# Cache compression in 48 parts inside one prompt attention phase, decode attention behind it

**Profile.** How to read it: one execution, slowest core, us unless ns; L and a number is a source line. 1 busy time by engine, 2 the same in 40 slices (tenths; PEclk the granted TensorE clock), 3 DMA queues, 4 the chain that set the end, 5 groups by cost and what they waited for, 6 DMA issues and landing times. The chain is left out here.

```text
span 2405.4 us, 37489 instructions
## 1 busy us (share of the span) xinstructions
PE 2023.9 (84%) x13405; PEld 1877.1 (78%) x13405; DVE 971.0 (40%) x2083; ACT 674.7 (28%) x1404; POOL 49.5 (2%) x89
## 2 busy tenths in 40 slices
PE   3987989885999677746786399999999999999895
PEld 3966878674999566625665299999999999999885
DVE  6214733216322255545554244333233322335645
ACT  4212501302223244413443333321011110213432
POOL 2000000000000000000001000000000000000000
PEclk9988999896999799978989599999999999999998
DMA  3110022314222111021111211111111111111112
GB/s 110 35 35 1 0 79 61 114 59 128 78 80 81 38 49 48 13 63 40 49 36 49 104 51 35 52 44 44 44 44 52 44 44 44 44 39 40 53 42 81
DMA packets 116351, 129.14 MB, mean 54 GB/s; under 512 B 16321, under 2 KB 96090, under 8 KB 115434
## 3 DMA queue, kind: packets, MB, share of 16 engines
q1 hardware_dynamic: 107674, 119.62, 15.9%
q10 hardware_dynamic: 8592, 8.42, 1.0%
HBM read 118.75 MB, written 13.44 MB: 55 GB/s over the span
## 5 line engine op out<-in xcount | busy, mean ns | idle before, releaser
L313 PE MATMUL banks<-normed_high,dense_high 128*128 128x344 f32 x1248 | 401.7, 322 | 18.1 <-DVE ple_result L2270 11.2
L314 PE MATMUL banks<-normed_low,dense_high 128*128 128x344 f32 x1248 | 399.6, 320 | 0.0
L315 PE MATMUL banks<-normed_high,dense_low 128*128 128x344 f32 x1248 | 399.4, 320 | 0.0
L313 PE MATMUL banks<-xn_high,dense_high 128*128 128x344 f32 x720 | 232.9, 323 | 33.6 <-DVE dense_low L305 25.3
L313 PEld LDWEIGHTS banks<-normed_high,dense_high 128*128 128x128 f32 x1248 | 235.3, 189 | 21.0 <-DVE ple_result L2270 13.3
L295 ACT ACTIVATE dense_high<-dense_raw 128x1024 fp32r<-128x1024 f32 (+1 forms) x92 | 90.3, 981 | 548.2 <-PE banks L315 493.3
L314 PEld LDWEIGHTS banks<-normed_low,dense_high 128*128 128x128 f32 x1248 | 235.2, 188 | 0.2
L315 PEld LDWEIGHTS banks<-normed_high,dense_low 128*128 128x128 f32 x1248 | 235.4, 189 | 0.0
L315 PE MATMUL banks<-xn_high,dense_low 128*128 128x344 f32 x720 | 231.6, 322 | 0.0
L314 PE MATMUL banks<-xn_low,dense_high 128*128 128x344 f32 x720 | 231.5, 322 | 0.0
L1406 PE MATMUL banks<-identity_sb,probs 128*128 128x128 f32 x528 | 92.0, 303 | 99.2 <-ACT probs L1463 69.5
(11 more groups left out here) (363 smaller groups left out, 3684.4 us busy)
## 6 DMA issues: line engine op xcount, KB each, us to landing
dense_raw<-in_w_gate_up SPq DMA_DIRECT2D x44, 512.0 KB, 3.6
cache_rows<-in_cache_cmp SPq DMA_DIRECT2D x256, 64.0 KB, 1.8
dense_raw<-in_w_down SPq DMA_DIRECT2D x16, 512.0 KB, 3.5
x_chunk<-in_x SPq DMA_DIRECT2D x8, 516.0 KB, 3.8
h<-in_x ACTq DMA_DIRECT2D x1, 4128.0 KB, 13.7
out_y<-result SPq DMA_DIRECT2D x8, 516.0 KB, 3.0
recurrent_raw<-in_w_feature SPq DMA_DIRECT2D x8, 512.0 KB, 3.5
query_raw<-in_w_feature SPq DMA_DIRECT2D x8, 512.0 KB, 3.6
```

The source lines that it names most:

```text
L313: self.nc.tensor.matmul(out, self.high[:, s, k], high[:, k, cols(g)], start=k == 0, stop=False)
L314: self.nc.tensor.matmul(out, self.high[:, s, k], low[:, k, cols(g)], start=False, stop=False)
L315: last = self.nc.tensor.matmul(out, self.low[:, s, k], high[:, k, cols(g)], start=False, stop=k == n - 1)
```

**Old kernel.**

- time, median of three: 2412.78 us
- profiled execution, own time: 2407.19 us
- its span: 2405.4 us
- TensorE busy: 2023.9 us, 84%
- VectorE busy: 971.0 us, 40%
- ScalarE busy: 674.7 us, 28%
- mean granted TensorE clock: 0.932
- compress_cache matmuls: 602 to 804 us
- prompt attention, first and second part: 824 to 1038 us, 1095 to 1300 us

**Task.**

```python
def compress_kv(kv, pos, w1, w2):
    n_half = L // CMP_STRIDE
    halves = kv[:, :n_half * CMP_STRIDE].reshape(B, n_half, CMP_STRIDE, 2, N_KV_HEADS, HEAD_DIM)
    h_lo = jnp.einsum('bnschd,csdf->bnchf', halves + posh[0][:, :, None, :], w1h[:, 0])
    h_hi = jnp.einsum('bnschd,csdf->bnchf', halves + posh[1][:, :, None, :], w1h[:, 1])
    hid = jax.nn.silu(h_lo[:, :-1] + h_hi[:, 1:])
    return jnp.einsum('bnchf,cfd->bnchd', hid, w2)
...
    kv_blocks = compress_kv(kvc_all, cmp_pos, cmp_w1, cmp_w2)
    o_cmp, p_cmp = compressed_attention(q_a, kv_blocks, qpos)
    top_idx, sel_ok = select_blocks(p_cmp, qpos, kvs_all.shape[1])
    o_slc = selected_attention(q_a, kvs_all, top_idx, sel_ok, qpos)
    o_win = window_attention(q_a, kv_ext, win_kpos, qpos, win_prefix.shape[1])
    o_nsa = (gate_a[:, :, 0] * o_cmp + gate_a[:, :, 1] * o_slc + gate_a[:, :, 2] * o_win)
```

**Modification.** The cache is compressed in 16 steps (8 rows of keys, then 8 of values), each in three parts, one part at the head of each of the first 48 of 64 attention units. The two attention phases are one, its tiles in another order, and silu is built from tanh. Decode scores and values follow it. Pages go through four small buffers, four pages each; the split rows lie where the gated rows (`gate_b`) and `v_hg` were, and `gate_b` goes to DRAM and comes back in `decode_values`. The value product has one bank in place of two, and bank 7 takes all of the compression.

```diff
+VALUES_EARLY = 5
...
+CHUNK = 4
+QUADS = PAGES // CHUNK
...
+def load_four(sp, m, first, target, source, arrived):
+    registers = m.page_registers
+    if not registers:
+        registers += [sp.alloc_register(f"page_{k}") for k in range(CHUNK)]
+    sp.load(registers, m.table[0:1, bass.ds(first, CHUNK)])
+    for k, register in enumerate(registers):
+        page = page_number(sp, register)
+        sp.dma_start(target(k), source(page)).then_inc(arrived, 16)
+def load_raw(sp, m, i):
+    h, q = i // QUADS, i % QUADS
+    c, n = h // DEC, h % DEC
+    load_four(sp, m, n * PAGES + q * CHUNK, lambda k: m.raw[q][:, k // 2, (k % 2) * P:(k % 2 + 1) * P],
+              lambda page: m.dram["cache_cmp"][bass.ds(page, 1), c].rearrange("a p f -> p (a f)"), m.page_in[q])
+def load_slot_part(sp, m, cache, b, slot, q, arrived):
+    load_four(sp, m, b * PAGES + q * CHUNK,
+              lambda k: slot[:, 2 * q + k // 2, (k % 2) * P:(k % 2 + 1) * P],
+              lambda page: cache[bass.ds(page, 1)].rearrange("a p f -> p (a f)"), arrived)
+def load_slot(sp, m, cache, b, slot, arrived):
+    for q in range(QUADS):
+        load_slot_part(sp, m, cache, b, slot, q, arrived)
...
+            sp.dma_start(m.dram["gated"], m.gate_b[:]).then_inc(gate_saved, 16)
+            for q in range(QUADS):
+                load_raw(sp, m, q)
+            sp.wait_ge(gate_saved, 16)
...
-def compress_cache(nc, m):
...
-        for i in range(QT):
+        for i in (7, 0, 6, 1, 5, 2, 4, 3):
+            first = max(0, i - WINDOW // P)
             units.append((g, i, "slc", 0, i + 1))
-            o = QT - 1 - i
-            first = max(0, o - WINDOW // P)
-            units.append((g, o, "near", first, o + 1 - first))
+            units.append((g, i, "near", first, i + 1 - first))
...
-def prompt_attention(nc, m, part, cache):
+def attend_and_compress(nc, m):
...
+        def step_of(u):
+            return u // 3, u % 3
+        def chunks_of(u):
+            h, r = step_of(u)
+            if h + 1 >= STEPS:
+                return []
+            return [QUADS * (h + 1) + q for q in ((0, 1), (2,), (3,))[r]]
+        def rows_of_step(part, h):
+            return part[h % 2]
...
-            for b in range(DEC - 1):
-                load_pages(sp, m, cache, b, m.slots[b], pages_in)
-            sp.wait_ge(pages_in, 16 * PAGES * (DEC - 1))
+            for i in range(QUADS, QUADS * STEPS):
+                sp.wait_ge(chunk_split, i - QUADS + 1)
+                load_raw(sp, m, i)
+                j = i - QUADS * (DEC + 2)
+                if 0 <= j < 4 * QUADS:
+                    if j == 0:
+                        sp.wait_ge(filled, 3 * DEC)
+                    load_slot_part(sp, m, m.dram["slc_k"], j // QUADS, m.key_slots[j // QUADS], j % QUADS, keys_in)
+            sp.wait_ge(filled, 3 * STEPS)
+            for b in range(4, DEC):
+                load_slot(sp, m, m.dram["slc_k"], b, m.key_slots[b], keys_in)
+            for b in range(VALUES_EARLY):
+                load_slot(sp, m, m.dram["slc_v"], b, m.value_slots[b], values_in)
+            sp.wait_ge(keys_in, 16 * PAGES * DEC)
+            sp.wait_ge(values_in, 16 * PAGES * VALUES_EARLY)
...
+            compressed = m.bank[7]
+            def group(h, f, l, parts):
+                c = h // DEC
+                out = compressed[:, l * 256:l * 256 + width].rearrange("p (a x) -> p a x", a=PAGES)
+                high, low = (rows_of_step(part, h) for part in (m.rows_high, m.rows_low))
+                for s in parts:
+                    moving = [part[:, :, s].rearrange("p a k n -> p a (k n)") for part in (high, low)]
+                    w_high, w_low = (w[c][:, l, s, f * P:(f + 1) * P] for w in (m.w1_high, m.w1_low))
+                    nc.tensor.matmul(out, w_high, moving[0], start=s == 0, stop=False)
+                    nc.tensor.matmul(out, w_high, moving[1], start=False, stop=False)
+                    last = nc.tensor.matmul(out, w_low, moving[0], start=False, stop=s == PAIRS - 1)
+                return last
+            def blocks(h):
+                pe.wait_ge(hidden_ready, 2 * h + 2)
+                for k in range(KVH):
+                    for f in range(2):
+                        if h < DEC:
+                            last = nc.tensor.matmul(compressed[:, 0:n_half], m.w2_k[:, f, k], hidden[:, f, k],
+                                                    start=k == 0 and f == 0, stop=k == 1 and f == 1)
+                        else:
+                            last = nc.tensor.matmul(compressed[0:n_half, k * HEAD:(k + 1) * HEAD],
+                                                    hidden[:, f, k], m.w2_v[:, f], start=f == 0, stop=f == 1)
+                last.then_inc(blocks_done, 1)
+                return last
+            def compress(u):
+                h, r = step_of(u)
+                if h > STEPS or (h == STEPS and r):
+                    return
+                last = None
+                if r == 0:
+                    if h:
+                        pe.wait_ge(over_kept, 2 * h)
+                        pe.wait_ge(sum_ready, 2 * h)
+                    if h < STEPS:
+                        pe.wait_ge(chunk_split, QUADS * (h + 1))
+                        if h == DEC:
+                            pe.wait_ge(weights_split, 2)
+                        last = group(h, 0, 1, range(PAIRS))
+                    if h:
+                        blocks(h - 1)
+                    if h < STEPS:
+                        last.then_inc(filled, 1)
+                elif r == 1:
+                    pe.wait_ge(over_kept, 2 * h + 1)
+                    if h:
+                        pe.wait_ge(blocks_kept, h)
+                    group(h, 0, 0, range(PAIRS))
+                    group(h, 1, 1, range(4)).then_inc(filled, 1)
+                else:
+                    pe.wait_ge(sum_ready, 2 * h + 1)
+                    group(h, 1, 1, range(4, PAIRS))
+                    group(h, 1, 0, range(PAIRS)).then_inc(filled, 1)
...
-                if u >= 2:
-                    pe.wait_ge(weighed, u - 1)
-                o = m.bank[6 + u % 2]
+                if u >= 1:
+                    pe.wait_ge(weighed, u)
+                o = m.bank[6]
...
+                compress(u)
...
+            def split_high(i):
+                h, q = i // QUADS, i % QUADS
+                act.wait_ge(page_in[q], 16 * CHUNK * (h + 1))
+                if h >= 2:
+                    act.wait_ge(filled, 3 * (h - 1))
+                copy(chunk_of(m.rows_high, i), raw[q]).then_inc(chunk_high, 1)
+            def keep_over(h, f):
+                act.wait_ge(filled, 3 * h + 2 * f + 1)
+                n = 2 * h + f
+                if h and not f:
+                    act.wait_ge(blocks_done, h)
+                if n:
+                    act.wait_ge(sum_ready, n)
+                else:
+                    act.wait_ge(zeroed, 1)
+                for k in range(KVH):
+                    part = m.bank[7][:, 256:256 + width].rearrange("p (a k n) -> p a k n", a=PAGES, k=KVH)[:, :, k]
+                    last = copy(over_high[:, k, 0:n_half].rearrange("p (a n) -> p a n", a=PAGES), part)
+                last.then_inc(over_kept, 1)
+            def keep_blocks(h):
+                act.wait_ge(blocks_done, h + 1)
+                to = m.kc_cache[:, h] if h < DEC else m.vc_cache[:, h - DEC]
+                nc.scalar.activation(to, m.bank[7][:, 0:n_half], ACT.Copy, scale=0.5).then_inc(blocks_kept, 1)
+            def tanh(h, f):
+                act.wait_ge(sum_ready, 2 * h + f + 1)
+                nc.scalar.activation(gate_t[:, f], before[:, f], ACT.Tanh, scale=0.5).then_inc(tanh_ready, 1)
...
+            for i in range(QUADS):
+                split_high(i)
             for u in range(U + 1):
+                h, r = step_of(u)
+                if h < STEPS and r != 1:
+                    keep_over(h, r // 2)
+                if r == 0 and 0 < h <= STEPS:
+                    keep_blocks(h - 1)
+                for i in chunks_of(u):
+                    split_high(i)
                 if u < U:
                     exponentials(u, 0)
+                if h < STEPS and r:
+                    tanh(h, r - 1)
...
+            def split_low(i):
+                q = i % QUADS
+                dve.wait_ge(chunk_high, i + 1)
+                nc.vector.tensor_tensor(chunk_of(m.rows_low, i), raw[q], chunk_of(m.rows_high, i).bitcast(F32),
+                                        ALU.subtract).then_inc(chunk_split, 1)
+            def sums(h, f):
+                dve.wait_ge(filled, 3 * h + f + 2)
+                dve.wait_ge(over_kept, 2 * h + f + 1)
+                column = 2 * (h // DEC) + f
+                for k in range(KVH):
+                    part = m.bank[7][:, 0:width].rearrange("p (a k n) -> p a k n", a=PAGES, k=KVH)[:, :, k]
+                    last = nc.vector.scalar_tensor_tensor(
+                        out=before[:, f, k].rearrange("p (a n) -> p a n", a=PAGES), in0=part,
```

(237 more changed lines are left out.)

128 lines of the change are left out of this document (44 added, 84 removed).

**After the run.** Faster: a run takes 3.8% less time than it did.

The changed kernel takes 2319.71 us (median of four, 2318.18 to 2327.24) against 2413.28 us before (four runs): ratio 0.9623, 95% interval 0.9598 to 0.9648, 93.6 us less. The profiled execution took 2320.16 us, with a span of 2318.2 us and a mean granted clock of 0.941.

The account below looks back on a forecast made before the run. TensorE was taken to bound the compression but not the attention. Overlap saving 91 us, plus 35 us from decode and a phase start, less 25 us of costs, gave 101 us saved: 2,310 us, range 2,265 to 2,345 us.

Parts of the forecast that it names:

- The main cause: In compression and attention, pieces fill TensorE's idle time without saving matmuls: 532 us against 623 us, a saving of 91 us.
- A unit with a piece takes 8.9 us: First 48 attention units: with TensorE as the bound, 4.98 us plus a 3.9 us piece, 427 us for 48.
- the term "10 us" for residual waits and the single bank: Units with pieces: waits between pieces and one accumulation bank for product and outputs cost 10 us.
- The other 16 units keep 6.55 us: Attention units after the last piece: 6.55 us each as before, 105 us in all.
- ScalarE and VectorE have room: Units with pieces: each engine gains about 1.2 us over 2.8 and 3.6 us, well below 8.9 us.
- The last pages cost 10 us: After the last piece: 144 pages at 0.8 us take 115 us against 105 us of units left.
- Decode attention and one phase start less save 35 us: Decode attention: waits for the last slots go, 30 us; one start of an attention phase goes, 5 us.
- the gated rows cost 5 us: Writing the gated rows to DRAM and reading them back costs 5 us.
- The strongest way to the other side: Units stay chains and pieces add, 48 x 10.5 us; last pages take 196 us; near 2,465 us; slower given 0.04.
- the decode terms: Decode attention and its surroundings: 30 us of slot waits and 5 us of phase start saved, 5 us lost to gated rows.

Follow-up runs that it names:

- the run with the pieces alone: The changed kernel with all 48 compression pieces run ahead of the first attention unit, in the same phase; 2452.83 us.
- thin pieces: The changed kernel with only the first and last of eight row pairs multiplied, 1,152 of 1,536 compression matmuls left out; 2228.90 us.

**Why the prediction was right, and which of its terms were off.**

The forecast was 2,310 us with a range of 2,265 to 2,345 us; the kernel took 2319.71 us, against 2413.28 us before.

The main cause is the one named: TensorE idled for a quarter of every attention unit, and the compression, TensorE work that had stood alone, now fills that time. It is shown by one run: with the same phase, loads and decode order, but all pieces ahead of the units, the kernel takes 2452.8 us, 133 us more. TensorE's idle time in the compression and the attention fell from 120 of 642 us to 44 of 559 us. Set against a unit without a piece (6.25 us), a unit with one takes 9.4 us in the changed kernel, so a piece of 3.9 us of matmuls costs 3.1 us, and 2.5 us when VectorE weighs the outputs ahead of its splits.

The 133 us is not the net effect, since the pieces alone are slower than the old compression phase (284 us against 203 us), with one bank and late splits. The net reading, from the traces, which show 89.4 us up to the first dense matmul behind the attention: 40 us would have come without overlap had the compression kept its 203 us (17 us from quicker units, 405 us against 422 us; 17 us of gap less 10 us of later start; 16 us in the decode attention), and overlap gave the other 49 us (203 + 405 us in a row against 559 us). That split is an estimate from stretches of three traces, not a run.

Point by point:

- **A unit with a piece takes 8.9 us, 4.98 us of attention and 3.9 us of piece, as TensorE becomes the bound.** Measured 9.4 us. The 0.5 us is one wait: the product's single bank is freed late, because VectorE splits the next cache chunks before it weighs. With the weighing put first, and nothing else changed, the kernel takes 2292.9 us, 27 us less, a unit takes 8.8 us, and TensorE is busy 414.73 of 415 us. In the traces the stretch with pieces shortens by 29 us, of which 19 us is idle time of TensorE and the rest shorter busy time for the same matmuls, in part at a higher granted clock (1.00 against 0.99 over the stretch). The mechanism was right; the term "10 us" for residual waits and the single bank was too small by 17 us.
- **The other 16 units keep 6.55 us.** They take 6.3 us (15 of them from 1066.9 to 1161 us), and 6.25 us where all units ran without pieces. Their stretch is hardly shorter than the 105 us forecast, though: to the last unit's end it lasts from 1066.9 to 1171 us. Whether the quicker units come from the new order of tiles was not tried.
- **ScalarE and VectorE have room.** True for full pieces only. With three quarters of the matmuls of the compression left out, and the weighing first, a unit still takes 7.3 us, not 6.25 us. Their part of a piece and the eight matmuls left in it lengthen the unit, in shares that no run separates; 8.8 us of TensorE work covers it.
- **The last pages cost 10 us, at 0.8 us each.** They cost nothing, since they came faster: at 101 GB/s, 0.65 us a page. Four page numbers are read in one instruction, and SyncE issues 20 pages in 12.76 us, 0.64 us each, where the old loop issued 15 in 19.23 us, 1.28 us each; the last page lands 20 us before the attention ends. The loads do not slow the units either (97.7 us for 16 units with loads, 102.2 and 99.9 us without).
- **Decode attention and one phase start less save 35 us, the gated rows cost 5 us.** Scores fell from 57 to 47 us and values from 38 to 32 us, 16 us. Both waits for the last slots went, 17.8 and 16.9 us, but the wait for window keys, queued behind 32 late value pages, rose from 2.5 to 15.9 us. With the window keys first that wait was 4.3 us, and the kernel took 2313.9 us, too near to 2319.7 us for its interval to tell. The gap of 17 us ahead of the attention went too, against a start 10 us later. No wait of the changed kernel names the gated rows; what they cost was not measured by itself. The sum of these terms is 23 us against the 30 us forecast.

The strongest way to the other side, pieces that add in full to an unchanged chain, did not happen for the chain: it was covered. The errors partly cancelled, so that the distance of 10 us from the forecast is in part luck. The bank term cost 17 us more, the decode terms gave 7 us less, and the pages gave back 10 us. The remaining 4 us or so lie in no term: they are the distance between what the traces show (89.4 us) and the medians (93.6 us).

The Trainium skill, page "Perfetto Trace Analysis", section "Optimization Strategy", says that where the most contended engine changes between regimes, interleaving them may help. Here it helped, 2319.7 us against 2413.3 us, although the busiest engine did not change: TensorE was busy 202.45 of 204 us in the compression and, ahead of VectorE with 115.19 us, 162.59 of 214 us in the attention. The Trainium skill, page "Perfetto Trace Analysis", section "Matmuls", advises that independent matmul groups rotate through PSUM banks so that evacuation overlaps. In the run with the pieces alone TensorE waited 24.5 us for its one bank, and in the changed kernel 19.0 us for the bank of the value product, which agrees; with the weighing first the latter wait was gone with the same one bank.

**What to carry to other kernels.**

Work that fills another stage's idle time costs its own duration less the idle time it covers: here 3.9 us of matmuls cost 3.1 us a unit, and 2.5 us once the last avoidable wait was gone. When work is put into another stage's queues, look at each in-order queue for the instruction that frees a shared buffer and put it ahead of the newcomers: one swapped pair on VectorE was worth 27 us, close to a third of what the whole change had brought. The sum of a wait is not what its removal is worth: here 19.0 us of waits gave 27 us, while in the kernel with thin pieces, where TensorE was not the bound, 17.3 us of the same wait gave 10 us.

**What the runs showed of the hardware that was not expected.**

- The rate of small page loads followed how they are issued, and the DMA engines had room in each case. The same 64 KB pages came at about 48 GB/s with one page number read at a time in a loop, at a DMA share of 0.12 over the first attention part before, and at about 101 GB/s with four read in one instruction and the loop unrolled, at 0.36 over 1056 to 1151 us after. Reading four and unrolling came together, and no run separates them. The compression before also read four numbers at once, but in a loop, and took 0.82 us a page (196 pages in 160.03 us), though those loads also had to wait for their buffers.
- Loads at 95 GB/s beside the attention did not lengthen its units: 97.7 us for 16 units with them, 102.2 and 99.9 us at 1 GB/s.
- A unit grew although neither ScalarE nor VectorE was near its limit. From 612 to 960 us, in the kernel with thin pieces and the weighing first, TensorE was busy 295.41, VectorE 239.71 and ScalarE 182.87 of 348 us, and a unit took 7.3 us instead of 6.25 us.
